# One PE reordering in a hybrid GLA / convolution / MoE layer: the decay product moves in front of the second half of the first weight unit

## Chip, cores and metric

The kernel runs on one NeuronCore of one Trainium2 chip. The metric is the device time of one execution in microseconds (us), taken as the median of several runs. Engines are named as in the profile: PE is TensorE, DVE is VectorE, ACT is ScalarE, POOL is GpSimd, SP is SyncE.

## What is computed

One layer, for 256 prompt tokens and 2048 latent tokens of width 1024. The part that matters here is the mixer's input side. In the reference, cut down:

```python
h = rmsnorm(x) * (1 + scale1) + shift1
proj = einsum('btd,dc->btc', h, w_in)          # q, k, v, r, zf, zb, ga, gg
gf = log_sigmoid(zf @ w_decay_f + b_decay_f) / TAU
gb = log_sigmoid(zb @ w_decay_b + b_decay_b) / TAU
# gated linear attention: both directions, chunks of 64, decays exp(cumsum(g))
# conv branch: u = ga * sigmoid(gg); depthwise conv, 31 taps; LayerNorm; swish
```

The 32 columns `z` (16 forward, 16 backward) are small; the product `z @ w_decay` is the decay product of this document. Behind the mixer come the output projection, a second norm, 16 experts with chosen tokens, and a final norm; the change does not touch them.

## The kernel before

The work has three stages one behind the other: the mixer's input side and attention ("stage 2", up to about 715 us), the output projection and routing, then the experts. Stage 2 goes through five blocks of tokens: the prompt (256 tokens), then latent blocks 0 to 3 of 512 tokens each. Every engine has its own program, and its instructions run in the order in which they are written; engines meet through semaphores only.

Every float32 product is split in a high and a low part. `three` (L1679 to L1682) issues three matmuls for each of the 8 pieces of the contraction, so a half of a weight unit (128 columns of `w_in`) is 24 matmuls. Ten weight units of two halves make up the projection of a block; `proj_half(b, j, q)` (L1684) does half q of unit j. Unit 0 is the first half of `ga`, unit 1 the first half of `gg`, unit 2 is k, unit 3 is q, units 4 and 5 the other halves of `ga` and `gg`, units 6 and 7 are v, units 8 and 9 are r.

PE in `stage2` (L1755) does, in this order for each block:

1. the product `z` (L1748, L1752) in two halves of the tokens; each waits until its rows of h are split: ACT makes the high part (L918), DVE the low part (`lo_rows`, L2437);
2. unit 0, both halves;
3. a wait for `s_zt` to reach 2 (L1770), and for some banks of the block before to be free (L1771 to L1773);
4. the decay product, 8 matmuls in four banks (L1775, L1776), each pair raising `s_dec`;
5. unit 1, both halves, then units 2 to 5, then `prompt_rest` or `latent_rest` with the attention's scores (L1897) and outputs among units 6 to 9.

`s_zt` is raised twice: by ACT, which copies the high part of `z` out of its bank (L926), and by DVE, which makes the low part (L2455). In DVE's program L2455 is the first instruction of a block, behind everything of the block before. The end of a latent block on DVE is, in order: convolution taps, `lo_rows` 0 and 1 of the next block, 4 taps, `lo_rows` 2 and 3, 6 taps, the last states (L2651), 12 taps (all L2620), a copy of the carried state (L2521), and the columns of the modulation (L2402).

What uses the decay product: DVE takes min(x + bias, 0) (L2465) and ACT abs(x + bias) (L933). Then ACT does the sigmoid of unit 1's first half (L1040, it waits for PE's `proj_half(b, 1, 0)`), then exp and ln over the decays (L937, L939), the sigmoid of unit 1's second half, and DVE goes on with the gated product for the convolution (`glu`, L2595), the difference (L2478) and the scans (L2482, L2483). `proj_lo` on DVE (L2446, prompt only) splits the weights; SP loads the next raw weights (L557) and stores the split ones (L585, L589) once it is done. In the latent blocks POOL loads the split weights back (L1457), each half when the half that used the same place two units before is done (`s_uh`).

Of the kernel before, what the change touches and what calls it, by code (L numbers as in the profile page):

```python
# [98 lines left out]
def hybrid_layer(nc, x_prompt, x_sample, state_gla_fwd, state_gla_bwd, c, c_ctx, norm_mix_g, norm_ffn_g,  # L99
# [9 lines left out]
    with ctx:  # L109
# [397 lines left out]
        def rows_done(b, eng, n):  # L507

            if b.prompt:
                b.wait(eng, s_hlo, 1)  # L510
            b.wait(eng, s_xn, b.NT + (n - 1 if b.prompt else n))

        def modulated(b, eng, t):

            if b.prompt:
                eng.wait_ge(*((s_h32.sem, 1) if t == 0 else (s_silc, 2)))
            elif b.i == 0:
                eng.wait_ge(*((s_h32.sem, 2 + t // 2) if t % 2 == 0 else (s_silc, 3 + t // 2)))
            else:
                b.wait(eng, s_h32, t + 1)  # L520
# [1147 lines left out]
        def _(pe):  # L1668
# [15 lines left out]
            def proj_half(b, j, q):  # L1684

                s = j % 2
                if b.prompt:
                    pe.wait_ge(s_lo[s], 2 * (j // 2) + q + 1)
                else:
                    b.wait(pe, s_w[s][q], 16 * (j // 2 + 1))  # L1690
                proj_part(b, j, q, 0, KC, 0, b.T).then_inc(s_uh.sem, 2 if b.prompt and (j, q) == (9, 1) else 1)

            def proj_part(b, j, q, k0, k1, t0, t1):

                w = [w_part(b, j, q, i) for i in range(2)]
                for k in range(k0, k1):
                    last = three(psum[2 * (j % 2) + q][:, t0:t1], w[0][:, k, :], w[1][:, k, :], h_hl[:, 0, k, t0:t1],
                                 h_hl[:, 1, k, t0:t1], k == 0, k == KC - 1)
                return last
# [21 lines left out]
            def x_T(b, pb, t):  # L1721

                b.wait(pe, s_xn, t + 1)
                if pb is not None and pb.prompt:
                    if t == 0:
                        pb.wait(pe, s_u, 4)
                        pb.wait(pe, s_sg, 4)
                    elif t == 1:
                        pb.wait(pe, s_ue, pb.NC)
                        pb.wait(pe, s_pb, pb.NT)  # L1730
                    elif t == 2:
                        pb.wait(pe, s_oe, pb.NT)
                    else:
                        pb.wait(pe, s_r, 2)
                elif pb is not None:
                    if t == 0:
                        pb.wait(pe, s_abs, 4)
                        pb.wait(pe, s_min, 4)
                    elif t >= 2:
                        modulated(b, pe, t - 2)  # L1740
                banks = x_banks(b, t)
                for k in range(KC):
                    last = pe.transpose(psum[banks[k // 4]][:, 128 * (k % 4):128 * (k % 4) + 128],
                                        x_t[:, t, 128 * k:128 * k + 128], ident[:, :])
                last.then_inc(s_xT.sem, 1)

            def z_both(k, n):
                return pe.matmul(psum[6][0:64, 256 * n:256 * n + 256], wz_hl[:, k, :, :].rearrange("p s c -> p (s c)"),  # L1748
                                 h_hl[:, 0, k, 256 * n:256 * n + 256], start=(k == 0), stop=(k == KC - 1))

            def z_low(k, n):
                pe.matmul(psum[6][0:2 * RANK, 256 * n:256 * n + 256], wz_hl[:, k, 0, :],  # L1752
                          h_hl[:, 1, k, 256 * n:256 * n + 256], start=False, stop=False)

            def stage2(b, nb):  # L1755
                T = b.T
                b.wait(pe, s_pb, 0)
                for n in range(b.NT // 2):
                    rows_done(b, pe, 2 * n + 2)
                    z_both(0, n)  # L1760
                    z_low(0, n)
                    for k in range(1, KC):
                        z_low(k, n)
                        last = z_both(k, n)
                last.then_inc(s_z.sem, 1)
                for t in range(b.NT):
                    modulated(b, pe, t)
                proj_half(b, 0, 0)
                proj_half(b, 0, 1)
                b.wait(pe, s_zt, 2)  # L1770
                b.wait(pe, s_ue, 0)  # L1771
                b.wait(pe, s_oe, 0)
                b.wait(pe, s_modv, 0 if not b.prompt else 1)  # L1773
                for h in range(H):
                    pe.matmul(psum[4 + h][:, 0:T], wdec[:, 128 * h:128 * h + 128], z_hl[:, 0:T], start=True, stop=False)  # L1775
                    pe.matmul(psum[4 + h][:, 0:T], wdec_lo[:, 128 * h:128 * h + 128], z_hl[:, 0:T], start=False,  # L1776
                              stop=True).then_inc(s_dec.sem, 1)
                proj_half(b, 1, 0)
                proj_half(b, 1, 1)
                for j, free, n in ((2, s_u, 0), (3, s_sg, 0), (4, s_kfb, 0), (5, s_qfb, 0)):  # L1780
                    for q in range(2):
                        b.wait(pe, free, n + q + 1)
                        proj_half(b, j, q)
                        if nb is not None and not b.prompt and (j, q) in X_AT:
                            x_T(nb, b, X_AT.index((j, q)))
                if b.prompt:
                    prompt_rest(b, nb)
                else:
                    latent_rest(b, nb)
# [3 lines left out]
            def prompt_rest(b, nb):  # L1793
                b.wait(pe, s_u, 3)
                value_half(b, 6, 0)
                scores(b, 0)
                b.wait(pe, s_sg, 4)
                value_half(b, 7, 0)
                outputs(b, 0)
                x_T(nb, b, 0)  # L1800
                b.wait(pe, s_v, 1)
                proj_half(b, 8, 0)
                scores(b, 1)
                modulated(nb, pe, 0)
                proj_half(b, 8, 1)
                outputs(b, 1)
                b.wait(pe, s_v, 2)
                proj_half(b, 9, 0)
                for t in range(1, 4):
                    x_T(nb, b, t)  # L1810
                proj_half(b, 9, 1)
# [357 lines left out]
            last.then_inc(s_mu.sem, 1)  # L2169
            pe.wait_ge(s_wz, 5)  # L2170
            stage2(p, first)
            for i in range(NBLK - 1):
                stage2(Blk(i), Blk(i + 1))
            stage2(final, None)
            pe.drain().then_inc(s_ph, 1)
            prologue()
# [1198 lines left out]
```

## Time and profile before

| | |
|---|---|
| median of 3 runs | 2386.14 us (2383.22 to 2386.18) |
| the profiled execution: its time | 2393.92 us |
| the profiled execution: its span, first to last instruction | 2392.2 us |
| mean granted TensorE clock, as a share of 2.4 GHz | 0.968 |
| PE busy | 2235.2 us (93%) |
| DVE busy | 1666.1 us (70%) |
| ACT busy | 1192.6 us (50%) |

Every view is of the one profiled execution. Times in a view are us from the start of its span; a duration is that of the group on the line. A wait in brackets is idle time of the engine just before, with the instruction that ended it. PE's matmuls are pipelined: starts follow each other faster than the durations say, so the distance between starts is what one costs.

### The profile page before, as it was taken

Reading aid. Unit: us, or ns where it says so; the run is one execution under the profiler, and the core shown is the slowest. Engines: PE = TensorE matmul, PEld = TensorE weight load, DVE = VectorE, ACT = ScalarE, POOL = GpSimd, SP = SyncE. Lnnn points to the kernel's source line nnn. Section 1 sums busy time; section 2 is a strip of 40 time slices with the busy share of each in tenths; the row PEclk is TensorE's granted clock in tenths of the full one; section 3 lists DMA queues with packets and bytes.
Section 4 is the critical chain, followed back from the end, with each engine's and each line's share of the span. In section 5 each row is a group of like instructions: output and inputs, shape, how many; then the busy total and the mean of one; then the engine's idle time right before and its main releaser. Section 6 shows DMA issues by size and latency. Waiting matters only on the chain.

```text
span 2392.2 us, 43845 instructions
## 1 busy us (share of the span) xinstructions
PE 2235.2 (93%) x16687; PEld 2055.5 (86%) x16687; DVE 1666.1 (70%) x2946; ACT 1192.6 (50%) x1935; POOL 711.4 (30%) x654
## 2 busy tenths in 40 slices
PE   4889999999997899976999999999999999999995
PEld 4777888888786577753999999999999999999995
DVE  2879989898888766767666656666566656666585
ACT  3765373653434444422545554555545554455574
POOL 2000000000000211101254455544554455534541
PEclk8999999999998899987999999999999999999998
DMA  8986677757737566264476677666776677766986
GB/s 294 355 296 211 216 254 246 253 199 260 245 121 235 185 193 204 90 183 134 162 214 187 175 213 199 202 188 183 206 208 191 179 203 200 210 183 187 301 249 241
DMA packets 290437, 505.79 MB, mean 211 GB/s; under 512 B 26193, under 2 KB 233934, under 8 KB 274704
## 3 DMA queue, kind: packets, MB, share of 16 engines
q1 hardware_dynamic: 250406, 376.39, 48.2%
q0 software_dynamic: 39424, 126.64, 19.5%
q8 instruction: 78, 1.28, 0.2%
q10 hardware_dynamic: 490, 1.16, 0.1%
q14 instruction: 39, 0.32, 0.0%
HBM read 405.61 MB, written 98.53 MB: 211 GB/s over the span
## 4 chain that ended last, share of the span: by engine, by line
PE 59%; DVE 4%; DMA 3%; ACT 2%; issue 1%; SPq 0%; POOL 0%; DVEq 0%; ACTq 0%; POOLq 0%
PE bank L1680 18%; PE bank L1682 18%; PE bank L1681 18%; DMA out_dram<-work_exp 1%; PE bank L1934 1%; PE bank L1944 1%; DMA work_out<-park_c 1%; DVE work_exp L3026 1%; PE bank L2019 1%; DVE work_proj L2620 1%; PE bank L1952 0%; DMA work_out<-park_r 0%; DVE work_exp L3289 0%; ACT work_exp L1300 0%; PE bank L2200 0%
## 5 line engine op out<-in xcount | busy, mean ns | idle before, releaser
L1680 PE MATMUL bank<-act_hl_exp,hl_exp 128*128 128x288 f32 x3072 | 910.0, 296 | 12.7 <-DVE hl_exp L3205 8.4
L1681 PE MATMUL bank<-act_hl_exp,hl_exp 128*128 128x288 f32 x3072 | 907.3, 295 | 0.0
L1682 PE MATMUL bank<-act_hl_exp,hl_exp 128*128 128x288 f32 x3072 | 905.8, 295 | 0.0
L1680 PEld LDWEIGHTS bank<-act_hl_exp,hl_exp 128*128 128x128 f32 x3072 | 577.5, 188 | 13.7 <-DVE hl_exp L3205 10.2
L1682 PEld LDWEIGHTS bank<-act_hl_exp,hl_exp 128*128 128x128 f32 x3072 | 579.4, 189 | 0.0
L1681 PEld LDWEIGHTS bank<-act_hl_exp,hl_exp 128*128 128x128 f32 x3072 | 578.3, 188 | 0.0
L3205 DVE TENSOR_TENSOR hl_exp<-work_exp,hl_exp 128x1024 fp32r<-128x1024 f32 x192 | 231.4, 1227 | 204.7 <-ACT hl_exp L1260 204.7
L3205 DVE TENSOR_TENSOR hl_exp<-raw_exp,hl_exp 128x1024 fp32r<-128x1024 f32 x192 | 232.0, 1224 | 193.2 <-ACT hl_exp L1260 193.2
L2620 DVE SCALAR_TENSOR_TENSOR work_proj<-work_proj,wcv 128x392 f32<-128x392 f32 (+12 forms) x600 | 339.0, 637 | 1.2
L1260 ACT ACTIVATE hl_exp<-work_exp 128x1024 fp32r<-128x1024 f32 x192 | 199.2, 1054 | 201.3 <-PE bank L1682 201.3
L1260 ACT ACTIVATE hl_exp<-raw_exp 128x1024 fp32r<-128x1024 f32 x192 | 198.4, 1052 | 161.2 <-PE bank L1682 161.2
L1618 POOL DMA_INDIRECT x_rows<-work_exp x135 | 243.5, 1803 | 60.3 <-issue 36.0
L1595 POOL TENSOR_TENSOR act_hl_exp<-work_exp,act_hl_exp 128x288 fp32r<-128x288 f32 x128 | 155.3, 1231 | 355.9 <-ACT act_hl_exp L1286 355.9
L1680 PE MATMUL bank<-act_hl_proj,hl_proj 128*128 128x512 f32 (+1 forms) x640 | 238.6, 373 | 6.0 <-DVE hl_proj L2446 6.0
L1681 PE MATMUL bank<-act_hl_proj,hl_proj 128*128 128x512 f32 (+1 forms) x640 | 234.8, 367 | 0.0
L1682 PE MATMUL bank<-act_hl_proj,hl_proj 128*128 128x512 f32 (+1 forms) x640 | 234.7, 367 | 0.0
L1457 POOL DMA_DIRECT2D hl_proj<-park_w x80 | 43.0, 539 | 593.0 <-PE bank L1682 509.2
L1583 POOL DMA_INDIRECT work_exp<-h_rows,work_exp x135 | 161.9, 1199 | 50.0 <-issue 38.3
L1271 ACT ACTIVATE work_exp<-work_exp 128x256 f32<-128x256 f32 x240 | 102.2, 497 | 90.0 <-DVE work_exp L3216 88.4
L1680 PEld LDWEIGHTS bank<-act_hl_proj,hl_proj 128*128 128x128 f32 x640 | 123.4, 193 | 26.0 <-issue 7.6
L1682 PEld LDWEIGHTS bank<-act_hl_proj,hl_proj 128*128 128x128 f32 x640 | 123.0, 192 | 19.3
L1681 PEld LDWEIGHTS bank<-act_hl_proj,hl_proj 128*128 128x128 f32 x640 | 123.4, 193 | 18.1
(419 smaller groups left out, 3295.2 us busy)
## 6 DMA issues: line engine op xcount, KB each, us to landing
hl_proj<-park_w POOLq DMA_DIRECT2D x80, 1024.0 KB, 6.2
raw_exp<-in_w_e_gate_dram SPq DMA_DIRECT2D x32, 1024.0 KB, 5.9
raw_exp<-in_w_e_up_dram SPq DMA_DIRECT2D x32, 1024.0 KB, 5.9
work_exp<-in_w_e_gate_dram SPq DMA_DIRECT2D x32, 1024.0 KB
work_exp<-in_w_e_up_dram SPq DMA_DIRECT2D x32, 1024.0 KB, 5.9
raw_exp<-in_w_e_down_dram SPq DMA_DIRECT2D x32, 1024.0 KB, 6.2
work_exp<-in_w_e_down_dram SPq DMA_DIRECT2D x32, 1024.0 KB, 5.8
park_w<-hl_proj SPq DMA_DIRECT2D x8, 2048.0 KB, 12.2
```

What stands on the lines that cost most here:

```text
L1260: act.activation(half_out(j, q, 0, is_last(e)), half_in(src, j, q, is_last(e)), ACT.Copy).then_inc(s_hi, 1)
L1271: last = act.activation(h32e[:, k % 2, a:z], xT[:, k % 2, a:z], ACT.Identity, scale=A2q[:, cnd, k:k + 1], bias=sh2q[:, cnd, k:k + 1])
L1457: pool.dma_start(hl[:, j % 2, q], park_w[j, :, q]).then_inc(s_w[j % 2][q].sem, 16)
L1583: pool.indirect_dma_start(xg[:, b, :], None, h2_rows[:, :], bass.IndirectOffsetOnAxis(ap=ids_g[:, b:b + 1], axis=0)).then_inc(e_gat, 16)
L1595: pool.tensor_tensor(xe_hl[:, 1, k, :], h32e[:, k % 2, :], xe_hl[:, 0, k, :].bitcast(f32), ALU.subtract)\
L1618: pool.indirect_dma_start(x2_quarters[:, :], bass.IndirectOffsetOnAxis(ap=ids_s[:, b:b + 1], axis=0), y_t[:, b, :], None, compute_op=ALU.a ...
L1680: pe.matmul(out, lh, rh, start=first, stop=False)
L1681: pe.matmul(out, lh, rl, start=False, stop=False)
L1682: return pe.matmul(out, ll, rh, start=False, stop=last_)
L1934: ins = pe.matmul(psum[7 - h % 2][v:v + 64, 64 * cc:64 * cc + 64], S3[:, cc + 1, 128 * h + v:128 * h + v + 64], part("q", m, h)[:, 64 * cc ...
L2620: dve.scalar_tensor_tensor(out=ac[:, :, a0:a1], in0=uu[:, :, a0 + off:a1 + off], scalar=wcv[:, ct, w:w + 1], in1=ac[:, :, a0:a1], op0=ALU. ...
L3205: dve.tensor_tensor(half_out(j, q, 1, is_last(e)), half_in(src, j, q, is_last(e)), half_out(j, q, 0, is_last(e)).bitcast(f32), ALU.subtrac ...
```

## The change

The second half of unit 0 is issued behind the decay product and its waits; everything else stays.

```diff
                 for t in range(b.NT):
                     modulated(b, pe, t)
                 proj_half(b, 0, 0)
-                proj_half(b, 0, 1)
                 b.wait(pe, s_zt, 2)
                 b.wait(pe, s_ue, 0)
                 b.wait(pe, s_oe, 0)
...
                     pe.matmul(psum[4 + h][:, 0:T], wdec_lo[:, 128 * h:128 * h + 128], z_hl[:, 0:T], start=False,
                               stop=True).then_inc(s_dec.sem, 1)
+                proj_half(b, 0, 1)
                 proj_half(b, 1, 0)
                 proj_half(b, 1, 1)
```

## Rows read from the trace of the kernel before

**Rows 1.** Part 1 of the page: busy time, share of the span, instructions of each engine.

```profile
PE 2235.2 (93%) x16687; PEld 2055.5 (86%) x16687; DVE 1666.1 (70%) x2946; ACT 1192.6 (50%) x1935; POOL 711.4 (30%) x654
```

**Rows 2.** Windows: stretch, length, busy us by engine (instructions), granted clock, DMA share, GB/s.

```profile
311.58:436.02 124.44, 123.31 (x971) 107.35 (x970) 107.98 (x171) 67.21 (x107) 9.79 (x18) 1.00 0.68 226
435.96:449.01 13.05, 12.99 (x64) 10.68 (x64) 12.88 (x30) 6.88 (x12) 0.53 (x1) 1.00 0.96 363
```

**Rows 3.** PE timeline, latent block 1: start, us, instruction [idle before, what ended it].

```profile
303.07 0.39 PE L1682 MATMUL bank<-act_hl_proj,hl_proj 128*128 128x512 f32 x1
...
308.51 0.39 PE L1682 MATMUL bank<-act_hl_proj,hl_proj 128*128 128x512 f32 x1
309.63 0.50 PE L1775 MATMUL bank<-act_hl_proj,wdec 128*128 128x512 f32 x1 [0.73 <-DVE act_hl_proj L2455]
```

**Rows 4.** PE timeline, latent block 3, the first decay matmul.

```profile
589.86 0.50 PE L1775 MATMUL bank<-act_hl_proj,wdec 128*128 128x512 f32 x1 [0.73 <-DVE act_hl_proj L2455]
```

**Rows 5.** DVE timeline, end of latent block 1 and first instruction of block 2.

```profile
411.28 0.78 DVE L2630 COPY_PREDICATED work_proj<-keep,bank 128x256 f32<-128x256 uint32 x2 [1.66 <-PE bank L1897]
...
428.87 2.36 DVE L2437 TENSOR_TENSOR act_hl_proj<-work_proj,act_hl_proj 128x1024 fp32r<-128x1024 f32 x2
...
433.61 2.35 DVE L2437 TENSOR_TENSOR act_hl_proj<-work_proj,act_hl_proj 128x1024 fp32r<-128x1024 f32 x2
...
449.01 0.69 DVE L2455 TENSOR_TENSOR act_hl_proj<-bank,act_hl_proj 64x512 fp32r<-64x512 f32 x1
```

**Rows 6.** ACT timeline: prompt, latent block 0, end of latent block 1.

```profile
61.13 0.38 ACT L1040 ACTIVATE work_proj<-bank 128x256 f32<-128x256 f32 x1
...
170.32 0.60 ACT L1040 ACTIVATE work_proj<-bank 128x512 f32<-128x512 f32 x1 [1.89 <-PE bank L1682]
...
427.77 2.01 ACT L918 ACTIVATE act_hl_proj<-work_proj 128x1024 fp32r<-128x1024 f32 x2 [2.68 <-PE bank L1682]
```

**Rows 7.** PE timeline, prompt: first matmul of the moved half, first decay matmul.

```profile
54.23 0.28 PE L1680 MATMUL bank<-act_hl_proj,hl_proj 128*128 128x256 f32 x1
...
57.11 0.28 PE L1775 MATMUL bank<-act_hl_proj,wdec 128*128 128x256 f32 x1
```

**Rows 8.** DVE timeline, prompt and latent block 0.

```profile
51.44 0.42 DVE L2455 TENSOR_TENSOR act_hl_proj<-bank,act_hl_proj 64x256 fp32r<-64x256 f32 x1 [1.97 <-ACT act_hl_proj L926]
57.55 1.66 DVE L2465 TENSOR_SCALAR work_proj<-bank,col 128x256 f32<-128x256 f32 x4 [5.69 <-PE bank L1776]
...
152.78 0.68 DVE L2455 TENSOR_TENSOR act_hl_proj<-bank,act_hl_proj 64x512 fp32r<-64x512 f32 x1 [2.63 <-ACT act_hl_proj L926]
...
163.59 2.73 DVE L2465 TENSOR_SCALAR work_proj<-bank,col 128x512 f32<-128x512 f32 x4 [0.93 <-PE bank L1776]
```

**Rows 9.** Part 6 of the page: issues, KB each, median us to landing.

```profile
hl_proj<-park_w POOLq DMA_DIRECT2D x80, 1024.0 KB, 6.2
```

**Rows 10.** Windows, prompt, as in rows 2.

```profile
62.00:64.00 2.00, 2.00 (x19) 2.00 (x18) 1.85 (x5) 1.97 (x3) 0.00 (x0) 1.00 0.69 156
```

**Rows 11.** PE timeline: the first matmul behind four long idle stretches.

```profile
47.35 0.44 PE L1748 MATMUL bank<-act_hl_proj,wz_hl 128*64 128x256 f32 x1 [9.24 <-DVE act_hl_proj L2437]
...
118.41 0.36 PE L1680 MATMUL bank<-act_hl_proj,hl_proj 128*128 128x256 f32 x1 [3.34 <-DVE hl_proj L2446]
...
213.29 1.94 PE L1743 MATMUL bank<-ident,work_proj 128*128 128x128 f32 x8 [3.11 <-ACT work_proj L911]
...
658.60 0.55 PE L1680 MATMUL bank<-hl_proj,act_hl_proj 128*128 128x256 f32 x1 [5.20 <-DMA hl_proj<-park_w]
```

**Rows 12.** Windows: the stretches behind those idle times.

```profile
47.35:52.07 4.72, 4.72 (x22) 4.37 (x23) 2.54 (x3) 1.04 (x2) 0.00 (x0) 0.50 1.02 362
118.40:123.00 4.60, 3.11 (x24) 2.91 (x24) 3.30 (x7) 4.53 (x11) 0.00 (x0) 1.00 1.02 433
213.29:219.30 6.01, 6.01 (x19) 5.05 (x19) 6.01 (x10) 5.99 (x17) 0.00 (x0) 0.50 0.96 341
658.60:663.10 4.50, 4.50 (x21) 4.50 (x22) 4.50 (x8) 0.00 (x0) 0.00 (x0) 0.50 0.26 84
```

## The prediction

> **What bounds the kernel now.** I read the page's busy times first, then windows of the stage that the change touches, then the timelines of PE, DVE and ACT around the decay product in each of the five blocks. PE is busy 93% of the span, DVE 70% [rows 1], so the first thing to see is that PE has little to give. In latent block 1, from unit 1 to the next block's second half of z, PE is idle 1.13 us of 124.44 [rows 2]: whatever is added to PE's time there comes out at the end.
>
> Next, how the decay product is fed. In latent block 1 the last matmul of unit 0's first half starts at 303.07, that of the second half at 308.51, and the first decay matmul at 309.63, behind a wait of 0.73 us on DVE's L2455, the low part of z [rows 3]. So z is late already, with both halves of unit 0 in front of the wait. Block 3 has the same row [rows 4], block 2 repeats it.
>
> Why z is late: L2455 stands behind all of DVE's work for the block before. DVE ends the last rows of the next block at 433.61 + 2.35 = 435.96, starts L2455 at 449.01 [rows 5], and is busy 12.88 of the 13.05 us between [rows 2]. That is taps, states and copies in a fixed order. Nothing that PE does at that point makes it shorter. PE has meanwhile the second half of z and unit 0, which nearly fill the stretch.
>
> In the prompt and in latent block 0 it is otherwise: DVE waits for z there, and L2455 is done at 51.44 + 0.42 = 51.86 and 152.78 + 0.68 = 153.46 [rows 8], before unit 0's first half has ended (54.23 in the prompt [rows 7]; in block 0 DVE gets the decay product, which follows the second half, only at 163.59 [rows 8], so the first half ended near 157).
>
> **The change part by part.** No instruction is added or removed; 24 matmuls move behind a wait and 8 others, and no DMA is in the moved step.
>
> Latent blocks 1 to 3. The half that moves is (308.51 - 303.07) = 5.44 us of PE [rows 3]. Today it covers DVE's tail. With the change PE reaches the wait at 303.07 + 0.39 = 303.46 and still gets z for 309.63: an idle stretch of 6.17 us in place of 0.73. Decay product and moved half then follow one behind the other, and unit 1 starts 5.44 us later than now. Queued behind the waiting instruction is all the rest of PE's block, and everybody waits for that: ACT's sigmoid of unit 1's first half stands ahead of its exp and ln, and those ahead of DVE's scans. So the decay product is no earlier in these blocks, and the chain behind it is later. The load of unit 2's second half is released by the moved half; it lands 6.2 us after its issue [rows 9] and is needed three halves later, 3 x 5.44 = 16.3 us, so it stays covered.
>
> Is it paid once or three times? The end of a block on DVE is tied to PE again: DVE waits 1.66 us for PE's scores at 411.28 [rows 5], and its low rows at 428.87 [rows 5] follow ACT's high rows, which start at 427.77 after 2.68 us of waiting for PE [rows 6]. A later PE makes DVE's end of the block later by as much, and the next z is as late as before relative to PE. I count it three times: 3 x 5.44 = 16.3 us.
>
> The clock. After 5.20 and 9.24 us of idle [rows 11] the granted clock was 0.50, the 1.2 GHz level, for 4.50 and 4.72 us of work [rows 12]; after 3.11 us [rows 11] for 6.01 us [rows 12]. After 3.34 us [rows 11] it stayed at 1.00, the 2.4 GHz level [rows 12]. An idle of 6.17 us lies between 5.20 and 9.24, so I take the mean of their two stretches, 4.61 us. Half the work is done in that time, so the loss is 2.3 us per stall, with ends at 0 (no fall) and 3.0 (6.01/2). Three stalls: 6.9 us, between 0 and 9.0.
>
> The Trainium skill has a rule against this change: its page "TensorE: Matmul & The Clock Gate", section "HAM oscillation — how this bites in real kernels", says that a wait in front of a burst of matmuls puts the clock back to its half level, and that the price is half of the throttled time. By that rule each of the three stalls costs its half-speed stretch as well, as I have it; by the row at 118.41 alone, which kept the full clock, the sum below would be 6.9 us less.
>
> The prompt and block 0. Here the decay product comes earlier by 57.11 - 54.23 = 2.88 us [rows 7] and 5.44 us. ACT and DVE wait for it: DVE 5.69 and 0.93 us before L2465 [rows 8]. But the next step is ACT's sigmoid of unit 1, at 61.13 and at 170.32, the latter after 1.89 us of waiting for PE [rows 6], and unit 1 ends when it ends now. In the prompt, too, it starts right when PE's unit 1 is done. The lead is given back there: nothing in block 0. In the prompt DVE's split of unit 2 comes up to 2.88 us earlier, and with it the load of unit 4 and a store on SP's queue. The DMA engines had a hole there, 0.69 busy over 2.00 us [rows 10], so 0.62 us of transfers could be caught up. Bounds: a gain of the whole lead, 2.88, and a loss of the same 0.62 if the earlier load disturbs the store before it. I take a gain of 0.5, near the hole, because the later splits hang on the sigmoid that does not move.
>
> Sum: 16.3 + 6.9 - 0.5 = 22.7 us. The profiled execution took 2393.92 us (span 2392.2), so its successor would take 2416.6. It lies 7.8 above the median of the runs, 2386.14; the forecast is against the median: **2408.8 us**. About 0.2% (4.8 us) is what a measurement of this kernel can tell from no change.
>
> **The rivals.**
>
> A. The stall without the fall of the clock. For it: the row at 118.41 with 3.34 us of idle and a full clock behind it. Against it: that idle is about half as long as 6.17, and three of the four idles of over 3 us were followed by half speed. Time: 16.3 - 0.5 = +15.8, 2401.9.
>
> B. The stall is paid once. If DVE ran at its own pace to the end of a block, it would gain on the later PE, and from block 2 on z would be in time. For it: DVE has hardly a gap in the tail. Against it: the two ties to PE in rows 5 and 6. Time: 5.44 + 2.3 - 0.5 = +7.2, 2393.3.
>
> C. Not slower: the decay chain bounds. If the earlier decay product in the prompt and block 0 carried on through ACT and DVE, DVE would run ahead and reach L2455 of block 1 earlier. The place is that instruction; it decides from the point where DVE begins L2455 6.2 us earlier than now, so that PE does not stall behind half a unit. Price: the lead of 2.88 in the prompt, 0.93 in block 0, and 3 x 0.73 of wait that goes: -6.0, 2380.1. For it: DVE's 5.69 us idle in the prompt. Against it: the sigmoid that waits for PE's unit 1 takes the lead back in both blocks.
>
> D. Nothing to be measured: the tail on DVE is overlapped in a way that I don't see, and the time stays at 2386. PE runs its instructions in order, and the wait on z is in the row, so I see no reason for it.
>
> **How the numbers follow.** Forecast 0.80, A 0.10, B 0.05, C 0.03, D 0.02. Range: the low end is the stall without the clock and with the prompt's whole lead, 16.3 - 2.88 = +13.4, 2399.6; the high end is 3 x (5.44 + 3.0) = 25.3, plus the 3.0 between the lowest and highest run shown, 2414.4. Rounded, 2399 to 2415; forecast and A lie in it, B, C and D outside, so 1 in 10 is left out. B is slower by 0.3%. Slower: forecast, A and B, 0.95; within 0.2%: D, 0.02; faster: C, 0.03.
>
> **What would show it.** Right: in latent blocks 1 to 3 the first L1775 with some 6.2 us of idle ended by DVE's L2455, a granted clock of 0.50 in the 4 to 6 us behind each, the distance between the decay products of two latent blocks up by 7.7 from 140.1 us ((589.86 - 309.63) / 2, [rows 3, 4]), and DVE's work between its last low rows and L2455 still some 13 us. In the prompt and block 0 L1775 without a wait and ACT's L1040 where it was. Wrong: a wait of under 1 us in block 2 or 3 (B), matmuls at the full pace behind the stall (A), or L1040 earlier in the prompt (C).

## The result: 1% slower, by three stalls that nothing covers any more

| | before | after |
|---|---|---|
| median of 5 runs | 2386.18 us (2383.22 to 2389.95) | 2410.45 us (2407.31 to 2411.09) |
| ratio, 95% interval | | 1.0088 (1.0075 to 1.0100) |
| span of the profiled execution | 2392.2 us | 2405.5 us |

The ratio is +21.0 us, between 17.9 and 23.9; the two medians lie 24.3 us apart. The forecast was +22.7 (2408.8 against 2386.14).

What PE does in front of the decay product of latent blocks 1, 2 and 3, in the PE timeline of the kernel after (L1774 there is L1775 of the kernel before):

```profile
298.53 0.39 PE L1682 MATMUL bank<-act_hl_proj,hl_proj 128*128 128x512 f32 x1
...
305.11 0.79 PE L1774 MATMUL bank<-act_hl_proj,wdec 128*128 128x512 f32 x1 [6.19 <-DVE act_hl_proj L2455]
...
452.82 0.80 PE L1774 MATMUL bank<-act_hl_proj,wdec 128*128 128x512 f32 x1 [6.19 <-DVE act_hl_proj L2455]
...
600.09 0.80 PE L1774 MATMUL bank<-act_hl_proj,wdec 128*128 128x512 f32 x1 [6.18 <-DVE act_hl_proj L2455]
```

These answer to [rows 3, 4], where the same wait took 0.73 us. 298.53 is the last matmul of unit 0's first half; nothing stands between it and the wait. The releaser is the same instruction of DVE, and it stands where it stood in DVE's own order. DVE's timeline in the kernel after, at the end of block 1 and the start of block 2, to be compared with [rows 5]:

```profile
414.36 0.78 DVE L2630 COPY_PREDICATED work_proj<-keep,bank 128x256 f32<-128x256 uint32 x2 [1.67 <-PE bank L1897]
...
431.94 2.36 DVE L2437 TENSOR_TENSOR act_hl_proj<-work_proj,act_hl_proj 128x1024 fp32r<-128x1024 f32 x2
...
436.69 2.35 DVE L2437 TENSOR_TENSOR act_hl_proj<-work_proj,act_hl_proj 128x1024 fp32r<-128x1024 f32 x2
...
452.08 0.69 DVE L2455 TENSOR_TENSOR act_hl_proj<-bank,act_hl_proj 64x512 fp32r<-64x512 f32 x1
```

From the end of the last low rows to L2455 it is 452.08 - 439.04 = 13.04 us, 13.05 before. DVE waits for PE's scores for 1.67 us, 1.66 before. So the whole end of the block on DVE has gone along with the later PE, and z is as late as it was.

A second wait ends at nearly the same moment. The guard of unit 1's bank (`s_modv`, L1773 in the kernel before) stands in front of the decay product too, and waits until DVE has read the modulation's columns (L2402), the instruction just ahead of L2455. In block 1 of the kernel after:

```profile
304.18 0.16 DVE L2402 TENSOR_TENSOR mod<-bank,col 128x16 f32<-128x16 f32 x1
304.37 0.68 DVE L2455 TENSOR_TENSOR act_hl_proj<-bank,act_hl_proj 64x512 fp32r<-64x512 f32 x1
```

The columns are done at 304.34, z at 305.05. The profile names L2455, which came last. Had z been there already, the guard alone would have held PE to within 0.7 us of the same moment.

The windows behind the three stalls (length, busy us of PE, PEld, DVE, ACT, POOL, granted clock, DMA share, GB/s), the stall of block 1 itself first:

```profile
298.92:305.11 6.19, 0.00 (x1) 0.00 (x1) 6.13 (x14) 3.88 (x6) 0.53 (x1) 0.82 1.02 421
305.11:310.20 5.09, 5.09 (x13) 4.04 (x14) 5.05 (x9) 1.40 (x3) 0.00 (x0) 0.55 1.00 359
452.82:457.90 5.08, 5.08 (x15) 4.04 (x16) 5.04 (x9) 1.39 (x3) 0.00 (x0) 0.64 0.86 332
600.09:605.20 5.11, 5.11 (x16) 4.13 (x17) 2.91 (x4) 2.73 (x4) 0.00 (x0) 0.69 0.76 301
311.00:439.10 128.10, 126.97 (x988) 110.36 (x986) 104.36 (x165) 65.07 (x104) 10.31 (x19) 1.00 0.63 211
```

The clock falls during the stall (0.82 on the mean) and stays low for a while behind it: 0.55, 0.64 and 0.69 of full speed over about 5.1 us. With only the levels 0.5 and 1.0 (1.2 and 2.4 GHz) that is 4.6, 3.7 and 3.2 us at 1.2 GHz. The last row shows the rest of the block: the same 1.13 us of idle PE as in [rows 2]. Nothing is caught up there.

In the prompt and in block 0 the decay product stands where it was meant to, without a wait, and the next step waits for PE. ACT's timeline in the kernel after, against [rows 6]:

```profile
60.19 0.38 ACT L1040 ACTIVATE work_proj<-bank 128x256 f32<-128x256 f32 x1 [2.99 <-PE bank L1682]
...
168.95 0.60 ACT L1040 ACTIVATE work_proj<-bank 128x512 f32<-128x512 f32 x1 [2.62 <-PE bank L1682]
```

The sigmoid of unit 1 now waits 2.99 and 2.62 us for PE. Before, it waited 1.89 in block 0 and had no wait shown in the prompt. The lead is turned into waiting. In block 0 only about 1 of the 5.44 us gets as far as ACT: DVE's L2465, which had waited 0.93 us for PE [rows 8], now follows the scaling of the next block's rows without a wait. L1040 does stand a little earlier behind the first z matmul than before, 0.61 us in the prompt and 0.38 in block 0. But PE reaches the changed place earlier by the same 0.62 and 0.37 us (in the prompt 53.28 - 47.02 = 6.26 us behind the first z matmul, where it was 54.23 - 47.35 = 6.88), ahead of anything that was moved. Nothing of the lead is left.

**Why the two spans differ by 13.3 us only.** The three latent blocks are 20.5 us longer (table below), but in this one profiled execution the front of stage 2 was 4.19 us shorter and all that follows stage 2 was 2.71 us shorter (from L1944 to the end, 1676.48 against 1679.19). Most of the front's part is in a place that the change does not touch. Before the transposes of the next block's rows (`x_T`) in block 0, PE waits for ACT:

```profile
211.93 1.06 PE L1743 MATMUL bank<-ident,work_proj 128*128 128x128 f32 x8 [3.12 <-ACT work_proj L911]
```

```profile
211.93:218.00 6.07, 6.07 (x31) 5.18 (x32) 6.07 (x10) 6.05 (x17) 0.00 (x0) 1.00 0.94 311
```

The wait is as long as before (3.12, 3.11 in [rows 11]), but the clock behind it was 1.00 here and 0.50 there [rows 12]. In two executions of one and the same kernel below, it was 0.50 in one and 0.76 in the other. That is why single profiles are read here block by block. The table gives, for each kernel of this study, the distance between the first z matmuls (L1748) of successive blocks. "Front" is from the prompt's to block 1's, "last" from block 3's to the first matmul of the output stage (L1944, or the same instruction some lines lower). All in us, from the PE timelines:

| kernel | front | block 1 | block 2 | last | ratio to before |
|---|---|---|---|---|---|
| before | 245.30 | 140.12 | 140.12 | 140.12 | |
| the change | 241.11 | 147.72 | 147.27 | 145.90 | 1.0088 |
| m_first_two | 243.13 | 140.11 | 140.14 | 141.55 | 1.0011 |
| m_first_two_again | 244.69 | 140.12 | 140.11 | 139.87 | 0.9991 |
| m_block1 | 242.46 | 147.33 | 140.11 | 139.05 | 1.0032 |
| m_filler | 244.35 | 145.56 | 145.55 | 146.78 | 1.0068 |
| m_quarter | 243.39 | 145.55 | 144.43 | 144.68 | 1.0073 |
| m_early_z | 243.52 | 139.30 | 139.30 | 138.38 | 1.0002 |
| b_early_z | 241.78 | 139.30 | 139.30 | 139.66 | 0.9989 |
| m_early_rows | 241.25 | 139.91 | 139.90 | 139.13 | 0.9996 |
| b_early_rows | 244.40 | 139.90 | 139.95 | 137.28 | 0.9996 |
| m_best | 244.38 | 137.76 | 137.75 | 136.23 | 0.9969 |
| b_best | 243.53 | 137.76 | 137.76 | 136.84 | 0.9971 |

Names with m_ have the moved order, those with b_ the old one (m_block1 and the m_first_two pair have it in the named blocks only). Blocks 1 and 2 repeat within a few hundredths from kernel to kernel wherever the clock stays up. The front scatters by 4.2 us without regard to what was edited. The last block differs by 2.5 us among the four kernels that have the old order in it and the old place of z (before, both runs of m_first_two, m_block1). All that follows stage 2 took between 1676.3 and 1682.9 us in these thirteen profiles. The three blocks of the change are longer by 7.60, 7.15 and 5.78, together 20.5 us, which lies inside the measured interval of 17.9 to 23.9.

### The profile page after: what moved, and what is told of

It is laid out like the page before. It is cut to its first block, busy times and chain, and to the rows that moved or that the text cites. A ratio compares the mean times of both kernels' runs of the same rounds, so it can differ in the third digit from the quotient of the medians.

```text
span 2405.5 us, 43845 instructions
## 1 busy us (share of the span) xinstructions
PE 2233.0 (93%) x16687; PEld 2054.1 (85%) x16687; DVE 1666.3 (69%) x2946; ACT 1193.3 (50%) x1935; POOL 708.9 (29%) x654
## 4 chain that ended last, share of the span: by engine, by line
PE 60%; DVE 4%; DMA 3%; ACT 2%; issue 1%; POOL 0%; SPq 0%; DVEq 0%; ACTq 0%; POOLq 0%
PE bank L1680 19%; PE bank L1682 18%; PE bank L1681 18%; PE bank L1934 1%; PE bank L1944 1%; DMA work_out<-park_c 1%; DVE work_exp L3026 1%; DMA out_dram<-work_exp 1%; PE bank L2019 1%; DVE work_proj L2620 1%; DMA work_exp<-x_rows 0%; PE bank L1952 0%; DMA work_out<-park_r 0%; PE bank L2200 0%; DMA park_s<-work_proj 0%
## 5 line engine op out<-in xcount | busy, mean ns | idle before, releaser
L1680 PE MATMUL bank<-act_hl_exp,hl_exp 128*128 128x288 f32 x3072 | 909.8, 296 | 12.9 <-DVE hl_exp L3205 8.7
L1681 PEld LDWEIGHTS bank<-act_hl_proj,hl_proj 128*128 128x128 f32 x640 | 121.7, 190 | 17.9
```

The lines of the kernel that those rows point to most:

```text
L1680: pe.matmul(out, lh, rh, start=first, stop=False)
L1681: pe.matmul(out, lh, rl, start=False, stop=False)
```

## The experiments

Ratios are against the kernel before on the same chip, where it took 2387.67, 2388.37 and 2388.9 us (medians of 27 to 29 runs); a ratio r is written as (r - 1) x 2388 us.

**The moved order in the first two blocks alone** (m_first_two):

```diff
                 proj_half(b, 0, 0)
+                if not b.prompt and b.i > 0:
+                    proj_half(b, 0, 1)
...
-                proj_half(b, 0, 1)
+                if not (not b.prompt and b.i > 0):
+                    proj_half(b, 0, 1)
```

> The moved order in the prompt and latent block 0 alone, the old order in blocks 1 to 3. My theory (the cost is three stalls on the late low part of z in blocks 1 to 3, the lead in the first two blocks is given back at the sigmoid of unit 1): -0.5 us against the kernel before, between -2.9 and +0.6, so no change to be measured. Rival C (the earlier decay product carries on): -2.9 - 0.9 = -3.8 us. Rival that the order costs something in every block: two fifths of the 24 us, +9.7.

Measured 1.0011 (1.0002 to 1.0020): +2.6 us, between 0.5 and 4.8. That is outside what my theory had. In its trace the front is 2.17 us shorter and blocks 1 and 2 are as before. Two places that the edit does not touch are longer: the last block by 1.43 us and what follows stage 2 by 3.73 (1682.92). So the same kernel was run again; the expectation's words that no place in its trace was longer hold for the front and blocks 1 and 2 alone:

> The kernel of the run with the moved order in the prompt and block 0 alone, once more, to tell whether its +2.6 us (0.5 to 4.8) were real. My theory (the lead is given back, no place in its trace was longer): -0.5, interval around 1.000. Rival: +2 to +3 again, ratio 1.0008 to 1.0013.

Measured 0.9991 (0.9980 to 1.0002): -2.1 us, between -4.8 and +0.5. The two results do not repeat each other, so the first is not counted as an effect of the order. What follows stage 2 took 1679.20 us in this trace, as before. The table points the same way: over the eight kernels with the moved order in the first two blocks the front takes 243.2 us on the mean, over the five with the old order 243.5. Rival C (-3.8) has no support in the trace either: the wait of L1040 above takes the lead back. A gain or a loss of 1 us there can't be told from these runs.

**One stall alone** (m_block1, the same edit with the condition `b.prompt or b.i != 1`):

> The moved order in latent block 1 alone. My theory: one stall, 5.44 us of the moved half and 2.3 us of half clock, +7.7 against the kernel before, a third of the whole; the first L1774 of block 1 idle for 6.2 us, blocks 2 and 3 with 0.7 as before. Rival B (a stall is paid once, later ones are absorbed): the same +7.7, but then the change in all blocks should have cost no more than this, not 24. Rival that a later block gives the time back: under +5.

Measured 1.0032 (1.0021 to 1.0043): +7.6 us, between 5.0 and 10.3. The first decay matmul of blocks 1, 2 and 3 in its PE timeline:

```profile
306.52 0.79 PE L1776 MATMUL bank<-act_hl_proj,wdec 128*128 128x512 f32 x1 [6.18 <-DVE act_hl_proj L2458]
...
453.86 0.50 PE L1776 MATMUL bank<-act_hl_proj,wdec 128*128 128x512 f32 x1 [0.74 <-DVE act_hl_proj L2458]
...
593.97 0.49 PE L1776 MATMUL bank<-act_hl_proj,wdec 128*128 128x512 f32 x1 [0.73 <-DVE act_hl_proj L2458]
```

One block pays, 147.33 against 140.12, and the next is at 140.11 again. A stall is neither handed on nor paid back. Rival B falls with this and with the three equal stalls of the change.

**The stall filled with useless work** (m_filler):

```diff
                 proj_half(b, 0, 0)
+                if not b.prompt and b.i > 0:
+                    b.wait(pe, s_w[0][1], 16)
+                    proj_part(b, 0, 1, 0, KC, 0, b.T)
                 b.wait(pe, s_zt, 2)
```

> The change, and in blocks 1 to 3 PE does the moved half twice: once in front of the wait, its result overwritten, and once behind the decay product. That is 3 x 24 matmuls of useless work that fill the stall. My theory (6.9 of the 23 us are the clock that falls in the stall): no idle over 1 us there, granted clock 1.00 behind it, 3 x 5.44 = 16.3 - 0.5 = +15.8 us against the kernel before, so some 7 us faster than the change without the useless work. Rival (the clock has no part, the whole is waiting): as the change, +23 to +24.

Measured 1.0068 (1.0054 to 1.0081): +16.2 us, between 12.9 and 19.3. The wait in front of the decay product in block 1 and the window behind it:

```profile
308.53 0.50 PE L1777 MATMUL bank<-act_hl_proj,wdec 128*128 128x512 f32 x1 [0.73 <-DVE act_hl_proj L2458]
```

```profile
308.53:313.60 5.07, 5.07 (x22) 4.20 (x23) 5.04 (x9) 1.39 (x3) 0.00 (x0) 1.00 1.01 375
```

22 matmuls start in these 5.07 us, 13 in the 5.09 us behind the stall of the change. Blocks 1 and 2 are longer than before by 5.44 and 5.43 us: the 24 matmuls that were put in, to the hundredth. Against the change they are shorter by 2.16 and 1.72 us. That is what the clock costs, with the same work behind the wait. So in these two blocks the idle of PE cost more than useless matmuls in its place. The last block does not show it: it is 0.88 us longer than that of the change, where PE waits 6.42 us for weights later in the block and 4.63 in the change. In the whole time the difference is 4.8 us by the ratios, whose intervals overlap; the block distances carry this reading.

**Half the size** (m_quarter: in blocks 1 to 3, 12 of the 24 matmuls stay in front of the wait):

```diff
                 proj_half(b, 0, 0)
+                if not b.prompt and b.i > 0:
+                    b.wait(pe, s_w[0][1], 16)
+                    proj_part(b, 0, 1, 0, 4, 0, b.T)
...
-                proj_half(b, 0, 1)
+                if not b.prompt and b.i > 0:
+                    proj_part(b, 0, 1, 4, KC, 0, b.T).then_inc(s_uh.sem, 1)
+                else:
+                    proj_half(b, 0, 1)
```

> The change with half the size in blocks 1 to 3: only 12 of the 24 matmuls of unit 0's second half move behind the decay product. My theory: a stall of 0.73 + 2.72 = 3.45 us, unit 1 later by 2.72 us in each of three blocks, +8.2 against the kernel before if the clock stays at 1.00 behind a stall of that length, up to +15 (another 2.3 each) if it falls to 0.50 as it did behind longer ones. Rival (the cost doesn't follow the size of what is moved, for example a fixed price of the order): as the whole change, +21 to +24.

Measured 1.0073 (1.0060 to 1.0086): +17.4 us, between 14.3 and 20.5; my expectation ended at +15. The stall has the size that was foreseen, and the clock fell behind all three:

```profile
307.37 0.80 PE L1777 MATMUL bank<-act_hl_proj,wdec 128*128 128x512 f32 x1 [3.46 <-DVE act_hl_proj L2461]
```

```profile
307.37:314.00 6.63, 6.63 (x17) 5.28 (x18) 5.53 (x9) 2.93 (x5) 0.00 (x0) 0.56 0.80 281
452.90:460.00 7.10, 7.10 (x24) 5.69 (x25) 5.54 (x9) 3.39 (x5) 0.09 (x1) 0.76 0.62 247
597.34:604.00 6.66, 6.66 (x17) 5.27 (x18) 3.00 (x4) 4.03 (x5) 0.00 (x0) 0.55 0.57 228
```

These are 5.8, 3.4 and 6.0 us at 1.2 GHz. Blocks 1 and 2 are longer by 5.43 and 4.31 us; without the 2.72 that were moved, 2.71 and 1.59 are left for the clock. In these two traces the waiting follows the size and the clock does not: about half of the stall cost as much of it as the whole (2.16 and 1.72). The three blocks add to 14.3 us, the lower end of what the runs measured.

**The cause taken away** (m_early_z: the low part of z made earlier in DVE's order; the guard of unit 1's bank put where unit 1 is):

```diff
+            def z_low(b):
+                T = b.T
+                b.wait(dve, s_zt, 1)
+                dve.tensor_tensor(z_hl[64:128, 0:T], psum[6][0:64, 0:T], ...
...
-                b.wait(dve, s_zt, 1)
-                dve.tensor_tensor(z_hl[64:128, 0:T], psum[6][0:64, 0:T], ...
+                if b.prompt or b.i == 0:
+                    z_low(b)
...
                 taps(b, 106, 112)
+                z_low(nb)
                 states(b, 3)
...
-                b.wait(pe, s_modv, 0 if not b.prompt else 1)
+                if b.prompt:
+                    b.wait(pe, s_modv, 1)
...
+                if not b.prompt:
+                    b.wait(pe, s_modv, 0)
                 proj_half(b, 1, 0)
```

> The change, and on DVE the low part of z of blocks 1 to 3 is made before the last states and the last 12 taps of the block before, some 9 us earlier; the wait for the modulation's columns, which guards unit 1's bank, stands in front of unit 1 in these blocks. My theory (z's place on DVE is the whole cause): no stall in front of the decay product, the 24 us are gone, and the 3 x 0.73 us of the old wait too: -2.2 - 0.5 = -2.7 against the kernel before. Rival (the order itself costs, by its banks or by what comes later on ACT): still +10 or more.

Measured 1.0002 (0.9992 to 1.0012): +0.5 us, between -1.9 and +2.9; the expected -2.7 lies just outside. The first decay matmul of block 1 has no wait:

```profile
300.87 0.39 PE L1775 MATMUL bank<-act_hl_proj,wdec 128*128 128x512 f32 x1
```

The moved order is in this kernel in all five blocks, and the 21 us are gone; blocks 1 and 2 take 139.30, 0.82 us less than before. So the stalls were the whole cost, and they came from late places in DVE's order.

The edit takes two waits away, though: that for z, and that of the guard. No run moved z alone. DVE's timeline of this kernel ahead of block 1 tells what that would have done:

```profile
297.05 0.68 DVE L2456 TENSOR_TENSOR act_hl_proj<-bank,act_hl_proj 64x512 fp32r<-64x512 f32 x1
...
307.12 0.16 DVE L2405 TENSOR_TENSOR mod<-bank,col 128x16 f32<-128x16 f32 x1
```

z is ready at 297.73, 3 us before PE needs it at 300.87; the modulation's columns are read only at 307.28. With the guard left in front of the decay product PE would have stood still for 307.28 - 300.87 = 6.4 us, as long as in the change. That is an estimate from this trace. Behind the second half of unit 0, where the guard stands here, it holds nothing up.

**The same with the old order** (b_early_z):

> The order of the kernel before, with the low part of z made early on DVE in blocks 1 to 3. My theory: the 3 x 0.73 us of old wait go and nothing else, -2.2 to -2.5 against the kernel before, and within 1 us of the moved order with early z (which measured a ratio of 1.0002). Rival (the order itself costs some 3 us, in the first two blocks or in all): 3 us or more under the moved order with early z.

Measured 0.9989 (0.9980 to 0.9998): -2.6 us, between -4.8 and -0.5, as expected. Against the moved order that is 3.1 us less, which would speak for the rival. But blocks 1 and 2 take 139.30 us in both, to the hundredth, the intervals overlap, and the next two pairs have no such difference. I count it to the scatter that m_first_two showed.

**The low rows early as well** (b_early_rows, and m_early_rows with the moved order):

```diff
                     lo_rows(nb, 1)
-                taps(b, 102, 106)
-                if nb is not None:
                     lo_rows(nb, 2)
                     lo_rows(nb, 3)
+                taps(b, 102, 106)
```

> As the one before, and on DVE the low rows 2 and 3 of the next block stand right behind rows 0 and 1, with 4 taps behind them in place of ahead. My theory: the wait of 1.13 us in front of the second half of z goes as well, in three blocks: 3 x (0.73 + 1.13) = -5.6 us against the kernel before. Rival (DVE's own length bounds the blocks): -2.2 as without it.

> The same two shifts on DVE with the moved order on PE. My theory: the order is worth nothing once z is early, so the same as with the old order, -5.6 to -6.1 against the kernel before, the two within 1 us. Rival (the moved order costs some 3 us in the first two blocks, as the median of the run with the moved order there alone had it): -2 to -3.

Both measured 0.9996 (0.9987 to 1.0005, and 0.9988 to 1.0005): -1.0 us. The two orders are equal, but -5.6 was missed. The wait of 1.13 us in front of z is gone and two others have come, in PE's timeline of b_early_rows:

```profile
309.08 0.50 PE L1680 MATMUL bank<-act_hl_proj,hl_proj 128*128 128x512 f32 x1 [0.96 <-DVE mod L2405]
...
326.30 0.50 PE L1680 MATMUL bank<-act_hl_proj,hl_proj 128*128 128x512 f32 x1 [0.58 <-DVE work_proj L2603]
```

The first is unit 1, which waits for the modulation's columns to be read out of its bank, the second unit 2, which waits for the gated product. The columns stand late in DVE's order, behind the taps. The gated product waits itself, 7.68 us, for ACT's second sigmoid of unit 1 (L1040); ACT's chain up to that begins with DVE's use of the decay product, which stands behind the scaling of the next block's rows. Blocks 1 and 2 take 139.90, more than with early z alone.

**These two taken away too** (b_best, m_best):

```diff
                 z_low(nb)
+                if b.mod:
+                    mod_tiles(b, 4 * MOD1 + 2 * MODB * b.i, 2 * MODB)
                 states(b, 3)
...
-                if nb is not None and not b.prompt:
+                if nb is not None and not b.prompt and b.i == 0:
                     x_rstd(nb)
                     x_scale(nb)
...
                                       ALU.add, ALU.min).then_inc(s_min.sem, 1)
+                if nb is not None and not b.prompt and b.i > 0:
+                    x_rstd(nb)
+                    x_scale(nb)
```

(`mod_tiles` goes from the end of DVE's block.)

> The old order on PE, DVE's low rows and low part of z early as in the two runs before, and of what then held PE up (0.96 us in front of unit 1 on the modulation's columns, 0.58 us in front of unit 2 on the gated product) both causes taken away: on DVE the modulation's columns stand right behind the low part of z, and the scaling of the next block's rows behind the use of the decay product. My theory: blocks 1 to 3 shorter by 0.73 + 1.13 us each, -5.6 us against the kernel before, ratio 0.9977. Rival (something else on DVE or ACT bounds the block next): -1 to -3, as the two runs before.

> The same shifts on DVE with the moved order on PE. My theory: the order is worth nothing once nothing waits for it, within 1 us of the run with the old order. Rival (the moved order costs 3 us in the first two blocks): 3 us slower than that run. Rival (an earlier decay product is worth something once z is early): faster than it by 1 us or more.

Measured 0.9971 (0.9962 to 0.9980) and 0.9969 (0.9959 to 0.9979): -6.9 us (between -9.1 and -4.8) and -7.4 us (between -9.8 and -5.0), both faster than either kernel of this case. Block 1 in b_best, from its first z matmul to the next block's, and the same stretch of the kernel before:

```profile
289.64:427.40 137.76, 137.76 (x1045) 119.76 (x1044) 123.36 (x203) 74.11 (x119) 10.83 (x20) 1.00 0.72 245
```

```profile
292.65:432.77 140.12, 138.25 (x1046) 119.65 (x1044) 123.43 (x203) 74.03 (x119) 10.84 (x20) 1.00 0.72 241
```

PE is busy from end to end, 137.76 of 137.76 us, where it was idle 1.87 us before. The block is shorter by 2.36 us; the other 0.49 us the view counts as busy in the kernel before, and no run shows what they are. With every wait gone the order of unit 0 and the decay product is worth nothing in either direction: 137.76 in both kernels.

## Why the prediction held, and where a term was off

- **The wait.** The forecast was an idle stretch of 6.17 us ended by L2455 in each of three blocks; it is 6.19, 6.19 and 6.18. That it comes from places late in DVE's order is shown by m_early_z, in which it is gone. The step was incomplete in naming L2455 alone: the guard on the modulation's columns, one instruction earlier on DVE, would have stalled PE almost as long. The forecast lost nothing by that, as both end within 0.7 us of each other.
- **Three times and not once.** Shown by the three stalls and by m_block1, where a stall costs its own block and no other. The tie of DVE's end to PE is there as read: 1.67 us of waiting for the scores.
- **The clock.** It fell behind all three stalls, so rival A is out. 2.3 us per stall was put too high for blocks 1 and 2: against m_filler it is 2.16 and 1.72. The half-speed stretch was taken as 4.61 us; the windows have 4.6, 3.7 and 3.2. So 6.9 us in the sum were 2.16 + 1.72 and, as half of 3.2, about 1.6: some 5.5. By the Trainium skill, page "TensorE: Matmul & The Clock Gate", section "HAM oscillation — how this bites in real kernels", the price is half of the throttled time. The traces agree: half of 4.6 and 3.7 is 2.3 and 1.8, against 2.16 and 1.72 measured.
- **The evidence for the clock.** [Rows 11] show four idles, and the prediction counts three of four of over 3 us as followed by half speed. The trace before has three more: 5.51 us at 32.88, 3.85 at 145.71 and 3.58 at 723.72, followed by 0.50, 0.50 and 0.60 over 4.1 to 5.3 us. They all speak for the fall. And the row at 118.41, on which rival A leaned, does not repeat: behind the same wait of 3.34 us the clock was 0.63 in the kernel after.
- **The last block.** The forecast had 7.7 for it and it is 5.78. A wait for weights later in that block, 5.20 us before [rows 11], is 4.63 after, and lies between 3.9 and 6.4 in the other kernels. The clock behind it differs too. The wait after, and the windows behind the wait, before and after:

```profile
675.15 0.55 PE L1680 MATMUL bank<-hl_proj,act_hl_proj 128*128 128x256 f32 x1 [4.63 <-DMA hl_proj<-park_w]
```

```profile
658.60:667.00 8.40, 8.40 (x54) 8.40 (x55) 8.40 (x16) 0.35 (x1) 0.00 (x0) 0.73 0.14 45
```

```profile
675.15:683.55 8.40, 8.40 (x58) 8.40 (x59) 8.40 (x15) 0.60 (x1) 0.00 (x0) 0.81 0.21 67
```

That is 4.5 us at 1.2 GHz before and 3.2 after, a loss of 2.27 and 1.60. With the moved half the block adds up: 5.44 + 1.60 (half of the 3.2 us behind the stall) - 0.57 (the shorter wait) - 0.67 (the clock behind it) = 5.80, against 5.78. The forecast had 2.3 where 1.60 stands and no term for the other two. These are chance: in the two executions of m_first_two, one kernel, the wait was 6.19 and 4.70.
- **The prompt and block 0.** That nothing is left of the lead held; in the prompt it ends at the sigmoid, as forecast, in block 0 for the most part already in front of DVE's L2465. The -0.5 us for the transfers in the prompt can't be told from nothing.
- **The sum.** 22.7 against +21.0 (17.9 to 23.9). For the three blocks the forecast had 23.2 and the traces have 20.5: the clock was put 1.4 us too high, and 1.2 us are the wait for weights and the clock behind it. With a scatter of several us in other places, the nearness of the two numbers shows less than the three stalls do.

## What to carry to other kernels

When a product is moved ahead of other work, the work that it passes may have been the cover of its operand: look up where the operand's producer stands in the order of its own engine, and whether that engine is free there. Look up every other wait in front of the product too, as the one that the profile names only hides those that end just before it. Here the producer was one 0.69 us instruction behind 13 us of other work on DVE, and a guard hung on its neighbour; putting the producer forward and the guard back made both orders of PE equal in blocks 1 and 2. A short idle on TensorE can be paid twice, as waiting and as slow matmuls behind it, and the second part need not get smaller with the first.

## What the runs showed of the hardware

- The same idle of 3.1 us before the transposes of block 0 was followed by a granted clock of 0.50, of 0.76 or of 1.00 in different executions (kernel before; m_first_two; the change). In the two runs of one kernel, m_first_two and m_first_two_again, it was 0.76 and 0.50:

```profile
212.72:218.70 5.98, 5.98 (x25) 5.21 (x26) 5.98 (x10) 5.96 (x17) 0.00 (x0) 0.76 0.96 341
```

```profile
212.45:218.50 6.05, 6.05 (x19) 5.09 (x20) 6.05 (x10) 6.03 (x17) 0.00 (x0) 0.50 0.96 332
```

- In the middle of dense work it fell behind each stall of 6.2 us (three in the change, one in m_block1, 0.62 over 5.08 us) and each of 3.46 us (three, m_quarter).
- Useless matmuls in a stall were cheaper than the stall in the two blocks that can be compared: m_filler's blocks 1 and 2 are 2.16 and 1.72 us shorter than those of the change.
